# Opening of a hybrid DeltaNet/Conformer + mixture-of-experts layer: four homes for the first conditioning blocks, bias in column layout, first transposed input in halves, another order of the first chunk

**Trace summary.** How to read it: one execution, slowest core, us unless ns; L and a number is a source line. 1 busy time by engine, 2 the same in 40 slices (tenths; PEclk the granted TensorE clock), 3 DMA queues, 4 the chain that set the end, 5 groups by cost and what they waited for, 6 DMA issues and landing times. The chain is left out here.

```text
span 2803.9 us, 48248 instructions
## 1 busy us (share of the span) xinstructions
PE 2477.0 (88%) x17776; PEld 1602.2 (57%) x17777; DVE 1350.3 (48%) x3718; ACT 814.9 (29%) x1792; POOL 501.7 (18%) x782
## 2 busy tenths in 40 slices
PE   6879999999999999999964799999999999999930
PEld 5668888888888888888743333333334334333310
DVE  1468888888888888888835000000000000000037
ACT  1214444334444434344320222212222222222211
POOL 0112222222322222222222011101111111001112
PEclk9889999999999999999965899999999999999975
DMA  9530000000000000000003899999999999999957
GB/s 358 187 113 18 30 26 21 31 31 31 15 31 16 31 31 31 15 31 30 11 35 146 325 414 373 426 387 411 385 380 423 378 426 375 424 420 409 361 228 313
DMA packets 84278, 569.51 MB, mean 203 GB/s; under 512 B 16189, under 2 KB 16573, under 8 KB 56138
## 3 DMA queue, kind: packets, MB, share of 16 engines
q1 hardware_dynamic: 67298, 525.47, 46.3%
q0 software_dynamic: 13824, 33.58, 3.0%
q10 hardware_dynamic: 3048, 9.34, 0.8%
HBM read 534.71 MB, written 50.40 MB: 209 GB/s over the span
## 5 line engine op out<-in xcount | busy, mean ns | idle before, releaser
L369 PE MATMUL pj_ps<-hT,win 128*128 128x128 f32 x5120 | 627.1, 279 | 3.6 <-issue 3.6
L369 PEld LDWEIGHTS pj_ps<-hT,win 128*128 128x128 f32 x5120 | 589.8, 192 | 20.3 <-issue 8.3
L1123 DVE SCALAR_TENSOR_TENSOR cvf<-cfpre,chp,cvf 128x128 f32<-128x128 f32 x1920 | 592.5, 371 | 12.6
L1796 PE MATMUL gate_ps<-longgu,xT 128*64 128x512 f32 x752 | 336.1, 600 | 32.3 <-DMA shortgu<-in_w_gate_dram 29.2
L1873 DVE TENSOR_TENSOR hid<-hid,up_ps 128x512 f32<-128x512 f32 x47 | 32.3, 688 | 670.3 <-PE up_ps L1796 670.3
L1813 PE MATMUL y_ps<-longdn,hidT 128*64 128x512 f32 x752 | 331.4, 593 | 20.1 <-ACT hidT L1859 20.1
L1796 PE MATMUL gate_ps<-shortgu,xT 128*64 128x512 f32 x752 | 336.1, 600 | 0.0
L1813 PE MATMUL y_ps<-shortdn,hidT 128*64 128x512 f32 x752 | 332.8, 595 | 0.0
L1796 PE MATMUL up_ps<-longgu,xT 128*64 128x512 f32 x752 | 330.4, 592 | 0.0
L1796 PE MATMUL up_ps<-shortgu,xT 128*64 128x512 f32 x752 | 330.4, 592 | 0.0
L1877 DVE COPY y<-y_ps 128x512 f32<-128x512 f32 x94 | 65.0, 692 | 381.2 <-PE y_ps L1813 381.2
(11 more groups left out here) (319 smaller groups left out, 3207.8 us busy)
## 6 DMA issues: line engine op xcount, KB each, us to landing
shortgu<-in_w_gate_dram SPq DMA_DIRECT2D x47, 2048.0 KB, 9.4
shortgu<-in_w_up_dram SPq DMA_DIRECT2D x47, 2048.0 KB
shortdn<-in_w_down_dram SPq DMA_DIRECT2D x47, 2048.0 KB, 13.4
longgu<-in_w_gate_dram SPq DMA_DIRECT2D x20, 2048.0 KB, 13.5
longgu<-in_w_up_dram SPq DMA_DIRECT2D x20, 2048.0 KB, 18.1
longdn<-in_w_down_dram SPq DMA_DIRECT2D x20, 2048.0 KB, 18.9
wout<-in_w_ada_dram SPq DMA_DIRECT2D x12, 2048.0 KB, 8.7
yy<-y_dram SPq DMA_DIRECT2D x16, 1024.0 KB, 11.9
```

The source lines that it names most:

```text
L369: mm = pe.matmul(pj[bank][:, g % 4, :], t.win[:, k, col + (g % 4) * P:col + (g % 4 + 1) * P], hT[:, k, :], start=(k == 0), stop=(k == KD - 1))
L1123: ins = dve.scalar_tensor_tensor(cvf[:, g, :], src, w, cvf[:, g, :], ALU.mult, ALU.add)
L1796: mm = pe.matmul(out[sides[side], :], xT[:, k, sides[side]], w[:, m * KD + k, :], start=(k == 0), stop=(k == KD - 1))
```

**Timings so far.**

| | before |
|---|---|
| time, median of 3 (range) | 2801.79 us (2800.98 to 2807.65) |
| profiled execution: its own time, and span | 2805.76 us, 2803.9 us |
| busy in the span: PE, PE loads, DVE, ACT, POOL | 2477.0, 1602.2, 1350.3, 814.9, 501.7 us |
| PE busy in 0:14, 14:42, 42:73, 73:98 us | 0.00, 20.79, 30.78, 24.59 us |
| PE busy in 98:109, 109:140, 140:220 us | 3.40, 27.94, 65.75 us |
| PE busy in 220:300 and in 1200:1280 us | 78.32 and 77.92 us |
| granted TensorE clock, share of full speed, in 14:42, 42:73, 73:98, 98:109, 109:140, 140:220 us | 0.83, 0.93, 1.00, 0.62, 0.80, 0.89 |

**Reference program.**

```python
c_act = jax.nn.silu(c)
mod = jnp.einsum("bd,de->be", c_act, w_ada[l]) + b_ada[l]            # 1024 -> 6 * 1024
shift1, scale1, gate1, shift2, scale2, gate2 = jnp.split(mod[:, None, :], 6, axis=-1)
h = rms_norm(x, norm_pre_mix[l]) * (1.0 + scale1) + shift1
h = hybrid_mixer(h, w_in[l], ...)      # proj = h @ w_in; q,k,v: causal conv of 4 taps, silu, gated delta rule;
                                       # z: silu gate; conformer part: GLU, causal conv of 31 taps, layer norm; @ w_out
x = x + gate1 * rms_norm(h, norm_post_mix[l])
h = rms_norm(x, norm_pre_ffn[l]) * (1.0 + scale2) + shift2
h = hierarchical_moe(h, ...)           # top-1 group, top-2 expert of 64 SwiGLU experts
x = x + gate2 * rms_norm(h, norm_post_ffn[l])
```

**Patch.**

- Blocks 2 and 3 get homes of their own, in the places of the v and z columns of w_in; all of blocks 0 to 3 are loaded without a wait. The v and z parts of w_in are loaded when blocks 2 and 3 were used, x of chunk 1 ahead of them.
- The bias of shift1, scale1, shift2 and scale2 is loaded in column layout (`adab`) and added by VectorE in `ada_read`; the bias matmul is left only for blocks 4, 5, 10 and 11.
- `ada_total(2)` comes ahead of `ada(3)`, and the first hT is made in two halves, the first ahead of `ada_evac(3)`.
- First chunk on ScalarE: the squares of chunk 1 (`front_ss(1)`) ahead of `front_z(0)`, then `front_gates(0)`, then `qkv(0)` (silu), then `front_hT(1)` and `front_decays(0)`. On GpSimd `front_gU(0)` comes ahead of `front_z(0)`.
- First chunk on VectorE: FIRST_LATE goes from 12 to 20, so that 8 more convolution rounds come ahead of turn 0; in turn 0 `ada_read(7)` comes behind the rest of the rounds.

```diff
         lgs = sb("lgs", [P, NR])
+        adab = sb("ada_bias", [P, 4 * KD])
         cact, selc = sb("c_act", [P, KD]), sb("tile_rows", [P, 1])
         wa = [t.wout[:, 4 * u:4 * u + 4, :].rearrange("p a (b c) -> p (a b) c", c=512) for u in range(2)]
+        wa += [t.win[:, :, 2 * DNW:3 * DNW], t.win[:, :, COL_Z:COL_Z + DNW]]
         pb = [h2n[:, 512 * u:512 * u + 512] for u in range(2)]
-        bias = x1[:, 0:512]
+        bias, barow = x1[:, 0:512], x1[0:2 * KD, 512:512 + P]

...
         masks_set, inverse_step = sem("masks_set"), sem("inverse_step")
-        params_in, rows_in, g1_in, wr_in, bias_cleared, bias_in, c_silu, selc_set, decay_exp = map(sem, (
-            "params_in", "rows_in", "g1_in", "w_r_in", "bias_cleared", "bias_in", "c_silu", "tile_rows_set", "decay_exp"))
-        wa_in = [sem("w_ada_in0"), sem("w_ada_in1")]
+        params_in, rows_in, g1_in, wr_in, bias_cleared, bias_in, adab_in, adab_ps, adab_set, c_silu, selc_set, decay_exp = map(sem, (
+            "params_in", "rows_in", "g1_in", "w_r_in", "bias_cleared", "bias_in", "ada_bias_in", "ada_bias_ps", "ada_bias_set", "c_silu", "tile_rows_set", "decay_exp"))
+        wa_in = [sem(f"w_ada_in{n}") for n in range(ADA_FIRST)]
         win_in = [sem(f"w_in_in{n}") for n in range(6)]
...
                  (0, 1, q_ps, cfa_evac, 1), (DNW, 0, k_ps, cfb_evac, 1), (2 * DNW, 1, v_ps, q_evac, 1))
+
+        def slot_of(n):
+
+            return n if n < ADA_FIRST else n % 2

...
             def load_ada(n):
-                if n >= 2:
-                    sp.wait_ge(ada_ps, n - 1)
-                sp.dma_start(wa[n % 2], dram["w_ada"].rearrange("(k p) n -> p k n", p=P)[
-                    :, :, n * 512:(n + 1) * 512]).then_inc(wa_in[n % 2], 16)
+                u = slot_of(n)
+                if n >= ADA_FIRST:
+                    sp.wait_ge(ada_ps, n - 3 if n < ADA_FIRST + 2 else n - 1)
+                sp.dma_start(wa[u], dram["w_ada"].rearrange("(k p) n -> p k n", p=P)[
+                    :, :, n * 512:(n + 1) * 512]).then_inc(wa_in[u], 16)

...
             for n, (first, last) in enumerate(WIN_PARTS):
+                if n == 4:
+                    load_x(1)
+                    sp.wait_ge(ada_ps, 3)
+                if n == 5:
+                    sp.wait_ge(ada_ps, 4)
                 sp.dma_start(t.win[:, :, first:last], dram["w_in"][:, :, first:last]).then_inc(win_in[n], 16)
...
                 load_ada(n)
-                if n == ADA_FIRST + 1:
-                    load_x(1)
             for u in range(2):
...

-                pe.wait_ge(wa_in[n % 2], 16 * (n // 2 + 1))
+                u, biased = slot_of(n), n // 2 in (2, 5)
+                pe.wait_ge(wa_in[u], 16 if n < ADA_FIRST else 16 * (n // 2))
                 pe.wait_ge(c_silu, 1)
...
                     col = k % (P // PT) * PT
-                    pe.matmul(ada_part[col:col + PT, :], cact[:, k:k + 1].to_broadcast([P, PT]), wa[n % 2][:, k, :],
-                              start=(k < P // PT), stop=(k >= P // PT and col > 0))
-                pe.wait_ge(bias_in, 16)
-                pe.matmul(ada_part[0:PT, :], ident[:, n:n + 1].to_broadcast([P, PT]), bias,
-                          start=False, stop=True).then_inc(ada_ps, 1)
+                    mm = pe.matmul(ada_part[col:col + PT, :], cact[:, k:k + 1].to_broadcast([P, PT]), wa[u][:, k, :],
+                                   start=(k < P // PT), stop=(k >= P // PT and not (biased and col == 0)))
+                if biased:
+                    pe.wait_ge(bias_in, 16)
+                    mm = pe.matmul(ada_part[0:PT, :], ident[:, n:n + 1].to_broadcast([P, PT]), bias, start=False, stop=True)
+                mm.then_inc(ada_ps, 1)

...
                 pe.wait_ge(selc_set, 1)
+                pe.wait_ge(adab_set, 1)
                 m, u = n // 2, n % 2
...
             pe.wait_ge(consts_set, 1)
+            pe.wait_ge(adab_in, 48)
+            pe.matmul(ada_sum[:, 0:2 * KD], barow, ident[0:2 * KD, 0:2 * KD], start=True, stop=True).then_inc(adab_ps, 1)
             ada(0)
...
             ada_total(1)
+            ada_total(2)
             ada(3)
-            ada_total(2)
             ada_total(3)
...

-            def front_hT(j):
+            def front_hT(j, first=0, last=KD):
                 act.wait_ge(xnT_ps, j + 1)
                 act.wait_ge(z_ps, j)
-                for k in range(KD):
+                for k in range(first, last):
                     ins = act.activation(hT[:, k, :], pj[1 - k // 4][:, k % 4, :], ACT.Identity, bias=t.B1[:, k:k + 1],
                                          scale=t.A1[:, k:k + 1])
-                ins.then_inc(hT_ready, 1)
+                if last == KD:
+                    ins.then_inc(hT_ready, 1)

...

+            act.dma_start(barow, dram["rows"][0, R_ADA:R_ADA + 2 * D].rearrange("(k p) -> k p", p=P)).then_inc(adab_in, 16)
+            for n in range(2):
+                act.dma_start(adab[:, (2 + n) * KD:(3 + n) * KD], dram["rows"][0, R_ADA + (3 + n) * D:R_ADA + (4 + n) * D].rearrange(
+                    "(p k) -> p k", p=P)).then_inc(adab_in, 16)
             act.dma_start(t.gaterow[:], row(R_ALOG, 2 * HEADS)).then_inc(rows_in, 16)
...
             front_ss(0)
-            for n in range(ADA_FIRST):
-                ada_evac(n)
+            ada_evac(0)
+            act.wait_ge(rows_in, 48)
+            act.activation(t.gaterow[:, 0:HEADS], t.gaterow[:, 0:HEADS], ACT.Exp).then_inc(decay_exp, 1)
+            ada_evac(1)
+            ada_evac(2)
+            act.wait_ge(sum_read, 3)
+            front_hT(0, 0, KD // 2)
+            ada_evac(3)
+            act.wait_ge(sum_read, ADA_FIRST)
+            front_hT(0, KD // 2, KD)
             act.dma_start(t.G1[:], row(R_NPM, D)).then_inc(g1_in, 16)
             act.dma_start(t.wr[:], dram["w_r"]).then_inc(wr_in, 16)
-            act.wait_ge(rows_in, 48)
-            act.activation(t.gaterow[:, 0:HEADS], t.gaterow[:, 0:HEADS], ACT.Exp).then_inc(decay_exp, 1)
-            act.wait_ge(sum_read, ADA_FIRST)
             act.wait_ge(params_set, 1)
-            front_hT(0)
             front_glu_a(0)
...
             ada_evac(5)
+            front_ss(1)
             front_z(0)
-            front_ss(1)
+            front_gates(0)
             ada_evac(6)
+            qkv(0)
             front_hT(1)
-            front_gates(0)
             front_decays(0)
-            qkv(0)
             turn(0, False, True, True)
...
             pool.wait_ge(params_set, 1)
-            front_z(0)
             front_rstd(1)
             front_gU(0)
+            front_z(0)
             front_EU(0)
...

-            o2_ready, o_scaled = sem("o2_ready"), sem("o_scaled")
+            o2_ready, o_scaled, scale_biased = sem("o2_ready"), sem("o_scaled"), sem("scale_biased")

...
                 if m == 0:
-                    ins = dve.tensor_copy(t.B1[:, half], ada_sum[:, 0:4])
+                    ins = dve.tensor_tensor(t.B1[:, half], ada_sum[:, 0:4], adab[:, half], ALU.add)
                 elif m == 1:
-                    ins = dve.scalar_tensor_tensor(t.A1[:, half], ada_sum[:, 0:4], 1.0,
+                    dve.tensor_tensor(t.A1[:, half], ada_sum[:, 0:4], adab[:, KD + 4 * u:KD + 4 * u + 4], ALU.add).then_inc(scale_biased, 1)
+                    dve.wait_ge(scale_biased, u + 1)
+                    ins = dve.scalar_tensor_tensor(t.A1[:, half], t.A1[:, half], 1.0,
                                                    t.chp[:, CH_NPRE + 4 * u:CH_NPRE + 4 * u + 4], ALU.add, ALU.mult)
...
                 elif m == 3:
-                    ins = dve.tensor_copy(t.B2[r, :], ada_sum[r, 0:KD])
+                    ins = dve.tensor_tensor(t.B2[r, :], ada_sum[r, 0:KD], adab[r, 2 * KD:3 * KD], ALU.add)
                 elif m == 4:
-                    ins = dve.scalar_tensor_tensor(t.A2[r, :], ada_sum[r, 0:KD], 1.0, t.chp[r, CH_NFFN:CH_NFFN + KD],
+                    dve.tensor_tensor(t.A2[r, :], ada_sum[r, 0:KD], adab[r, 3 * KD:4 * KD],
+                                      ALU.add).then_inc(scale_biased, 1)
+                    dve.wait_ge(scale_biased, 2 + u + 1)
+                    ins = dve.scalar_tensor_tensor(t.A2[r, :], t.A2[r, :], 1.0, t.chp[r, CH_NFFN:CH_NFFN + KD],
                                                    ALU.add, ALU.mult)
...
                 scaled_values(i)
+                cf_rounds(i, FIRST_LATE if isinstance(i, int) and i == 0 else LATE, CFT)
                 ada_turn(i, 7)
-                cf_rounds(i, FIRST_LATE if isinstance(i, int) and i == 0 else LATE, CFT)
                 if front:
...

-            LATE, FIRST_LATE = 27, 12
+            LATE, FIRST_LATE = 27, 20
             dve.memset(bias, 0.0).then_inc(bias_cleared, 1)
...
             dve.tensor_scalar(t.halfb[:], t.chp[:, CH_CFB:CH_CFB + 2 * CFG], 0.5, None, ALU.mult)
-            for n in range(ADA_FIRST):
-                ada_read(n)
+            dve.wait_ge(adab_ps, 1)
+            dve.tensor_copy(adab[:, 0:2 * KD], ada_sum[:, 0:2 * KD]).then_inc(adab_set, 1)
```

(11 more changed lines are left out.)

**Effect.** The kernel now needs 1.1% less time.

| | before | after |
|---|---|---|
| time, median of 4 (range) | 2803.76 us (2800.98 to 2807.65) | 2773.25 us (2771.58 to 2774.66) |
| profiled execution: its own time, and span | 2805.76 us, 2803.9 us | 2772.09 us, 2770.0 us |
| turn 0 begins: TensorE starts the last group of the decays of chunk 0 | 108.64 us | 98.93 us |
| turn 1 begins: the same for chunk 1 | 235.47 us | 212.12 us |
| turn 15 begins: the same for chunk 15 | 1397.65 us | 1365.77 us |

The ratio is 0.989, with a 95% interval of 0.9873 to 0.9907: faster by 1.1%, 30.5 us by the medians. The forecast was worked out from a median of three executions of the kernel before, 2801.79 us; here a fourth is counted with them.

A forecast was written before the change was run, and what follows sets the result against it. TensorE was taken to bound the mixer. Gains of 8.4 + 12.1 + 2.0 = 22.5 us, plus 1 for a third bias matmul, less 2 for new waits, gave about 21.5 us: 2780 us, range 2774 to 2789.

The forecast's parts named there:

- The step that failed: TensorE is busy 78.3 us of 80 from 220 us on, so gains of the first 156 us reach the end almost whole.
- The first projection starts earlier, but block 4 of the conditioning weights takes part of that back: Opening: first projection near 37.5 us instead of 41.98, but block 4 lands near 71, so 2.2 of 4.5 us are kept.
- ScalarE's order: End of the opening: reordered ScalarE work starts the column sums of squares near 104.7 us instead of 113.18, 8.4 us earlier.
- VectorE's order: Turn 0: 44 taps instead of 76 end near 124 us, before TensorE needs their sum at about 133; its wait goes whole.
- 8.4 us until the column sums of squares: End of the opening: column sums of squares start 8.4 us earlier, including 2.2 us kept at block 4.
- 12.1 for the wait: Turn 0: TensorE's 12.13 us wait for the sum of VectorE's taps disappears whole.
- 2.0 for two bias matmuls less: Turn 0: TensorE does two bias matmuls fewer, 1.0 us each, before it comes to the sum.
- 1 for a third behind the channel sum: Turn 0: a third bias matmul dropped gives 1 us more.
- 2 taken off for new waits in the chain of levels: Turn 0: 2 us deducted from the gain for short new waits in the chain of levels.
- The strongest rival: Turn 0: VectorE's chain, late blocks or w_out bring 12 and 2 us back as waits; some 7 us left, 2795 us.

**Why the prediction had the opening right and missed the loop.**

- **What the gain was.** The main cause of the 30.5 us is the opening with turn 0: by the two profiles 23.35 of the 33.9 us between the spans, more than half of it the 12.13 us that TensorE had waited for the channel sum. 8.5 us came in the loop over the turns, which the forecast took to be unchanged, and 2.0 behind it.
- **The step that failed.** The forecast said that what the first 156 us lose or gain should pass to the end almost whole, and so put the loop at nothing. It gave 8.5 us more: the same loop body ran 82.41 us per turn instead of 82.9 to 83.4. Without these 8.5 us the time would have been about 2782 us (an estimate: 2773.25 and 8.5), within the forecast 2774 to 2789.
- **The first projection starts earlier, but block 4 of the conditioning weights takes part of that back: right.** It was forecast to start near 37.5 us, with 2.2 us kept at block 4. It started at 38.29 (41.98 before) and kept 1.84 (71.33 instead of 73.17), behind a wait of 2.06 us for the load. The queue moves at some 390 to 410 GB/s almost without a pause from 14 us until all of w_in and that block have landed, so a better order of loads can here only close gaps.
- **ScalarE's order: right.** The column sums of squares were forecast at 104.7 us and found at 104.83 (113.18 before). With ScalarE's order alone undone in the changed kernel they were at 111.37, the decays of chunk 1 came 7.2 us later, and the time was 2782.91 us.
- **VectorE's order: right in its time, only half right in what does it.** The channel sum was forecast at 133 us without a wait, and found at 134.01 without one (155.54 with 12.13 us of waiting before). The forecast gave the credit to two things together: a conditioning read moved behind the convolution rounds, and 32 taps fewer in turn 0. With the 32 taps put back and the read left behind the rounds, the 76 taps ended at 133.1, TensorE still had no wait for the sum and the time was 2775.98 us; with the read put ahead as well the wait was 12.97 us and the time 2790.42 us. So it was the place of the read, which held back 76 taps for 12.5 us, that made the wait. The 8 rounds (32 taps) done ahead are worth at most 3.3 us.
- **The terms of the sum.** Forecast were 8.4 us until the column sums of squares, 12.1 for the wait, 2.0 for two bias matmuls less, 1 for a third behind the channel sum, and 2 taken off for new waits in the chain of levels: 21.5 us. Found were 8.35, 12.13, 1.05 and 1.82, and no new waits: the two waits of that chain in turn 0 are the same before and after (1.05 and 1.03 us each time). The two bias matmuls gave only half, as the 64 projection matmuls between them ran slower (8.04 us instead of 7.41). The stretch behind the sum gave 1.82: the third bias matmul had taken 1.39, and the stretch no longer begins at the low clock into which TensorE had fallen while it waited (0.52 in 155.5 to 166 us). The strongest rival, late blocks or VectorE's chain taking the 12 us back, did not happen.
- **Why the loop got faster.** In the kernel before VectorE stood idle for 4.4 us at the start of each turn from the second of the loop on, while instructions were fetched again (5 packets on the instruction queue per turn, none after). It made TensorE 1.4 us late by the first product with NT, with waits for attnT (0.44) and NT (0.23) in it; the kernel after has there a wait of 0.60 for tmp that the one before has not, so some 0.7 us per turn are left. The rest was VectorE's slack, which shows after as 3.2 us of idle time at L1129.
- **What sets that stall is the place of VectorE's loop in its instruction stream, shown in both directions.** Six empty instructions ahead of the loop in the kernel before took it away: the turns took 82.40 to 82.42 us, 8.53 us less from turn 1 to turn 15, and the time was 2800.16 us against 2806.01 beside it. Six instructions fewer in the changed kernel brought it back: 82.98 to 83.44 us in turns 2 to 12, 5 packets per turn, 2785.42 us instead of 2773.25. This part of the gain is thus no merit of what the change computes: it added six instructions ahead of the loop, and by luck they were enough.
- The Trainium skill, "Runtime: NRT & Kernel Launch", section "Instruction fetch mechanics", says that an engine holds two blocks of 256 instructions (TensorE more), filled in sequence, and that a taken branch to a place outside them waits for a fetch. The trace agrees in kind: packets on the instruction queue and the idle time stand together at the start of the turn, and VectorE has 296 records from one branch back to the next, a little more than one such block, so that its body can touch two blocks or three by where it starts (an estimate from that page's block size). That the number of blocks touched is the rule, no run here shows; only that six instructions decide.
- **What could have been read before.** The profile before had it: turn 1 took 82.41 us, turns 2 to 13 82.9 to 83.4, and 4.39 us of idle time by issue stood before VectorE's first instruction of the turn. The timeline had been read only up to 160 us, and of the loop only TensorE's busy time in two stretches (78.32 and 77.92 us of 80), which differ by just 0.4 us; the loop was taken as fixed because its code is.
- **Left open.** 2.0 us of the spans lie behind the start of turn 15, within what the seven profiles differ there, so nothing is claimed for them. Undone one at a time, VectorE's order cost 16.5 us and ScalarE's 7.2 us at the decays of chunk 1, but 2.7 of the 16.5 lie in an opening that came out slower in that execution; the other 21.0 leave 2.4 of the 23.35 us. The two extra homes and the bias in columns were not undone alone, and the 1.84 us at block 4 and the missing bias matmuls are all that the traces show for them. Nor was it tried what fewer or more than six instructions do.

**What to carry to other kernels.**

When one engine waits for another, look in the order of the second for a step that itself waits on something unneeded there: here one read of a late result held back 22 us of work, and moving it behind that work was worth 13.0 us, while making the work shorter added at most 3.3. In a kernel with a hardware loop, compare the first turn with the later ones: if the later turns are longer, an engine idles by issue at its first instruction of the turn, and an instruction queue carries packets in each turn, try a few empty instructions ahead of the loop. And before a change of the opening is judged by the total time, read the time per turn of both kernels, since an edit ahead of the loop moved it here by 0.7 us per turn.

**What the runs showed of the hardware that was not expected.**

- VectorE refetched instructions in each turn of a loop (5 packets, 0.04 MB) and stood still for 4.4 to 4.5 us at its start, or did neither, by six instructions ahead of the loop. The packets of queue q14 over the whole execution tell the two apart: 78 in the kernel before and in the changed one with six instructions fewer, 18 or 19 in the five others.
- A VectorE stall of 4.4 us costs the turn 0.7 to 0.8 us of 82.41, and adds up to 8.5 to 9.6 us over the 12 turns that have it.
- A wait of 12.13 us left TensorE at a granted clock of 0.52 for the next 10.5 us, so that the same two matmuls took 0.80 us instead of 0.39.
- The opening came out differently in two executions that run the same instructions up to turn 0: the changed kernel with the 8 rounds put back began turn 0 at 98.98 us, and the one with the read put ahead as well, which differs from it only inside turn 0, at 101.40, after a wait of 2.49 us for a part of w_in that the first had not.
